# Two heads per attention step, and packed projection tiles, in a two-layer streaming encoder

## The diff under test

- Projection of the mixer: indexer key and sparse key share one tile ("kk"), whose halves ScalarE copies into both halves of the two key buffers. The rotary key moves into free columns of the tile of sparse values and indexer weights; the repeated and half-swapped rotary keys are made from it by two products with constant selection matrices. 27 projection pieces instead of 30. The weights of the stick-breaking values come in four loads instead of two.
- Attention: a step is a head pair and a query block (17 steps instead of 34 units for each attention). Scores, biases, maxima, transposes and copies take two heads at once; there are three probability buffers of two heads. ScalarE scales the probabilities by the inverse sums before they are transposed. The values are multiplied with V as the weight and the transposed probabilities as the moving operand, so that the output comes out transposed, the two heads in the two halves of the partitions; the output transposes and the division go.
- The selection of the sample's block (block 4) stands behind the stick-breaking branch on VectorE.

```diff
-PC_MIX = 30 + 48 + 8
+N_IN = 27
+PC_MIX = N_IN + 48 + 8
...
-UNITS = [(p, s, e) for p in range(4) for s in range(NBLK) for e in range(2)] + [(4, 4, 0), (4, 4, 1)]
-N_UNIT = 2 * len(UNITS)
+STEPS = [(p, s) for p in range(4) for s in range(NBLK)] + [(4, 4)]
+N_STEP = len(STEPS)
...
-    t = ["kI"] + [f"qI{i}" for i in range(4)] + ["kC", "vw", "v0", "v1"]
+    t = ["kk"] + [f"qI{i}" for i in range(4)] + ["vw", "v0", "v1"]
...
+    t += [f"kA{i}" for i in range(4)] + [f"vA{i}" for i in range(4)] + ["pad"]
...
-FILLS = [[(0, 16), (16, 32), (32, 48), (48, 60), (60, 72)]] * 6 + [[(0, 24), (24, 48), (48, 60), (60, 72)]] * 2
+FILLS = [[(0, 16), (16, 32), (32, 40), (40, 48), (48, 60), (60, 72)], [(0, 24), (24, 48), (48, 60), (60, 72)]] * 4
...
+V_CHUNKS = 4
+LATE_TILES = TILES[8:12] + TILES[14:27]
...
+        probs = [region(14320, 2, 512), region(30280, 2, 512), region(31304, 2, 512)]
+        probT = [region(15344, 2, 512), region(16368, 2, 512)]
...
+        def step_of(l, c, q):
+
+            return (2 * l + c) * N_STEP + q
...
+        def copy_probs(eng, copy, l, c, q):
+
+            n, b = step_of(l, c, q), step_of(l, c, q) % 2
+            eng.wait_ge(S["pt_done"], n + 4)
+            eng.wait_ge(S["pv_done"], n + 1)
+            tiles = key_tiles(STEPS[q][1])
+            full = P * sum(t[1] == P for t in tiles)
+            ins = copy(probT[b][:, :, 0:full], PS[:, 2:4, 0:full])
+            for _, m, at, _ in tiles[full // P:]:
+                ins = copy(probT[b][0:m, :, at:at + P], PS[0:m, 2:4, at:at + P])
             ins.then_inc(S["pt_copied"], 1)
...
-                for i in range(15, 30):
-                    name = TILES[9 + i - 11]
-                    split_tile(name, u_h, u_lo, IN_PIECES[i][0], IN_PIECES[i][1])
+                    tile_span(l, f"qC{p // 4}", u_h, u_lo, IN_PIECES[10 + p // 4], 12 * (p % 4), 12 * (p % 4) + 12)
+                for i, name in enumerate(("kr", "krs")):
+                    tile(name, [(cst[64:96, 6 + i, :], vw_f[64:96, 0:TOK])])
+                for name in LATE_TILES[4:]:
+                    split_tile(name, u_h, u_lo, *IN_PIECES[PIECE_OF[name]][:2])
...
+                    if c == 0 or q == 0:
+                        pe.wait_ge(S["probs_ready"], step_of(l, c, q) + 2)
+                    else:
+                        pe.wait_ge(S["bias_ready"], step_of(l, c, q))
...
+                def transposes(q):
+                    n = step_of(l, c, q)
+                    pe.wait_ge(S["norm_ready"], n + 1)
+                    pe.wait_ge(S["pt_copied"], n + 2)
                     alone(pe)
+                    for e in range(2):
+                        for _, m, at, _ in key_tiles(STEPS[q][1]):
+                            ins = nc.tensor.transpose(PS[0:m, 2 + e, at:at + P], probs[n % 3][:, e, at:at + m], ident)
                     ins.then_inc(S["pt_done"], 1)
 
+                def values(q):
+
+
+                    p, s = STEPS[q]
+                    n, g = step_of(l, c, q), 5 * (2 * l + c) + p
+                    pe.wait_ge(S["pt_copied"], n + 3)
+                    if s in (0, 4):
+                        pe.wait_ge(S["branch_out"], g + 1)
                     if s == 4:
                         alone(pe)
                     tiles = key_tiles(s)
+                    for hp in range(1 if s < 4 else 4):
+                        for t, (_, m, at, vt) in enumerate(tiles):
+                            for e in range(2):
+                                h = 2 * p + e if s < 4 else 2 * hp + e
+                                hv = DH * h if c == 0 else 0
+                                if s < 4:
+                                    cols, pt = slice(P * s, P * s + P), probT[n % 2][0:m, e, at:at + P]
+                                else:
+                                    i = at + NEW * (h % 4)
+                                    cols, pt = slice(NEW * hp, NEW * hp + NEW), probT[n % 2][0:m, h // 4, i:i + NEW]
+                                ins = mm(PS[DH * e:DH * e + DH, 4 + g % 2, cols], V[0:m, vt, hv:hv + DH], pt,
+                                         start=t == 0, stop=t == len(tiles) - 1, skip_group_check=True)
                     ins.then_inc(S["pv_done"], 1)
 
-                def turn_pair(p):
-                    q = 5 * c + p
-                    pe.wait_ge(S["heads_normed"], q0 + p + 3)
-                    pe.wait_ge(S["branch_out"], q0 + p + 2)
-                    alone(pe)
-                    if p < 4:
-                        for s in range(NBLK):
-                            ins = nc.tensor.transpose(PS[:, 5, P * s:P * s + P], OT[:, q % 2, P * s:P * s + P], ident)
-                    else:
-                        for e in range(2):
-                            ins = nc.tensor.transpose(PS[0:DH, 5, P * e:P * e + P], OT[:, q % 2, DH * e:DH * e + DH], ident)
-                    ins.then_inc(S["ot_done"], 1)
+                def dense(i):
                     fill, a, b = FILL[i]
                     m = KD * c + fill
                     if a == 0:
                     if a == 48:
                         pe.wait_ge(S["gate_out"], l * N_MERGE + m + 2)
                     merge_span(l, m, 3, a, b)
+
+                if c == 0:
+                    pe.wait_ge(S["sb_out"], l * 5 + 5)
+                for i in range(N_STEP + 3):
+                    if i < N_STEP:
+                        scores(i)
+                    dense(2 * i)
+                    if 2 <= i < N_STEP + 2:
+                        transposes(i - 2)
+                    dense(2 * i + 1)
+                    if i >= 3:
+                        values(i - 3)
 
...
-                to_keys("kI", kI)
+                u = evac("kk")
+                for r, dst in ((0, kI), (DH, kC)):
+                    for e in range(2):
+                        to = dst[DH * e:DH * e + DH]
+                        A(to[:, 0:HALF], PS[r:r + DH, 2 * u, 0:HALF], ACT.Copy)
+                        A(to[:, HALF:SEQ], PS[r:r + DH, 2 * u + 1, 0:SEQ - HALF], ACT.Copy)
+                        ins = A(to[:, KEY_NEW:NKEY], PS[r:r + DH, 2 * u + 1, SEQ - HALF:HALF], ACT.Copy)
+                ins.then_inc(vacated[u], 1)
...
-                to_keys("kC", kC)
...
+                def softmax(q):
+                    n, b, w = step_of(l, c, q), step_of(l, c, q) % 2, keys(STEPS[q][1])[1]
+                    x = probs[n % 3]
+                    act.wait_ge(S["bias_ready"], n + 1)
+                        act.wait_ge(S["pt_done"], n + 1)
+                    for e in range(2):
+                        ins = A(x[:, e, 0:w], PS[:, e, 0:w] if c == 0 else x[:, e, 0:w], ACT.Exp,
+                                scale=SCALE_A if c == 0 else 1.0, bias=nbias[:, b, e:e + 1], accum_out=sums[:, b, e:e + 1])
+                    ins.then_inc(S["probs_ready"], 1)
+
+                def normalise(q):
+                    n, b, w = step_of(l, c, q), step_of(l, c, q) % 2, keys(STEPS[q][1])[1]
+                    act.wait_ge(S["rinv_ready"], n + 1)
+                    act.wait_ge(S["probs_ready"], n + 3)
+                    for e in range(2):
+                        ins = A(probs[n % 3][:, e, 0:w], probs[n % 3][:, e, 0:w], ACT.Copy, scale=rinv[:, b, e:e + 1])
+                    ins.then_inc(S["norm_ready"], 1)
+
+                def out_pair(p):
+                    g = 5 * (2 * l + c) + p
+                    act.wait_ge(S["pv_done"], step_of(l, c, min(4 * p + 3, N_STEP - 1)) + 3)
+                    if p < 4:
+                        A(dst[:, p, 0:SEQ], PS[:, 4 + g % 2, :], ACT.Copy).then_inc(S["branch_out"], 1)
+                        A(dst[:, :, SEQ:TOK], PS[:, 4 + g % 2, 0:P].rearrange("p (a b) -> p a b", a=4),
+                          ACT.Copy).then_inc(S["branch_out"], 1)
+
+                def dense(i):
+                    fill, _, b = FILL[i]
+                    if b == 48:
+                        gate(l, KD * c + fill)
+                    if b == 72:
+                        branch(l, KD * c + fill)
+
+                for i in range(N_STEP + 3):
+                    if c <= i < N_STEP + c:
+                        softmax(i - c)
+                    if c == 0 and 1 <= i <= N_STEP:
+                        normalise(i - 1)
+                    dense(2 * i)
+                    if c == 1 and 2 <= i < N_STEP + 2:
+                        copy_probs(act, lambda o, x: A(o, x, ACT.Copy), l, c, i - 2)
+                    if c == 1 and 1 <= i <= N_STEP:
+                        normalise(i - 1)
+                    dense(2 * i + 1)
+                    if i >= 6 and i % 4 == 2:
+                        out_pair((i - 6) // 4)
+                out_pair(4)
...
-                select(l, 4, 3)
                 dve.wait_ge(S["rows_ki"], 16 * (l * 2 + 2))
                 branch_b(l)
-                select_last(l, 3, 4)
+                select_last(l, 3, 3)
+                select(l, 4, 4)
...
+                def inverse(q):
+                    n, b = step_of(l, c, q), step_of(l, c, q) % 2
```

(146 more changed lines are left out.)

162 lines of the change are left out of this document (43 added, 119 removed).

## The program it belongs to

```python
u = rmsnorm(x, mix_pre_gain[l])                     # D_MODEL 1024
(q_lat, kv_lat, k_r, q_b, k_b, v_b, q_c, k_c, v_c, q_i, k_i, w_i, g_a, g_b, g_c) = split(u @ w_in[l])
# widths 384, 256, 32, 512, 512, 512, 512, 64, 64, 512, 64, 8, 1024, 1024, 1024
# A: latent attention, 8 heads of 64 + 32 rotary, chunk-causal
s = (q_nope @ k_nope + q_rope @ k_rope) * 96 ** -0.5
o_a = softmax(where(chunk_visible, s, -inf)) @ v
# B: stick-breaking attention, 8 heads of 64, causal
# C: indexer -> top-k keys, 8 query heads on one key head of 64, with relative bias
score = sum_h(relu(q_i @ k_i) * w_i)                # per query
_, sel = top_k(score, k)
o_c = softmax(q_c @ k_c[sel] * 64 ** -0.5 + bias) @ v_c[sel]
merged = sigmoid(g_a) * (o_a @ w_br[0]) + sigmoid(g_b) * (o_b @ w_br[1]) + sigmoid(g_c) * (o_c @ w_br[2])
x = x + rmsnorm(merged @ w_o[l], mix_post_gain[l])
```

## The kernel as it stood

| | |
|---|---|
| median of 3 runs | 3258.82 us (3257.35 to 3259.65) |
| profiled execution, its own time | 3259.87 us |
| span in the profile | 3258.1 us |
| TensorE matmul (PE) busy | 3078.2 us, 94% |
| TensorE weight load (PEld) busy | 2855.6 us, 88% |
| VectorE (DVE) busy | 1546.2 us, 47% |
| ScalarE (ACT) busy | 958.5 us, 29% |
| GpSimd (POOL) busy | 1067.7 us, 33% |
| mean granted TensorE clock, share of full speed | 0.982 |
| DMA | 255.48 MB, mean 78 GB/s |

### Profiler output for the unedited kernel

One profiled execution on the slowest core, in us unless ns is written; L12 is line 12 of the kernel. 1 busy time (PEld: TensorE's weight loads), 2 busy tenths in 40 slices (PEclk: granted clock), 3 DMA queues, 4 the chain that ended last, 5 costly groups with the idle time before them and its releaser, 6 DMA issues. The chain is left out here.

```text
span 3258.1 us, 54238 instructions
## 1 busy us (share of the span) xinstructions
PE 3078.2 (94%) x22974; PEld 2855.6 (88%) x22974; DVE 1546.2 (47%) x1857; ACT 958.5 (29%) x1519; POOL 1067.7 (33%) x499
## 2 busy tenths in 40 slices
PE   8999979999999989999899999799999899899997
PEld 7999977956878979999899999679578789899997
DVE  4554242862355446553265532338533554555523
ACT  3222233362333232222232222332623332322221
POOL 3434323312222323343333433333022324244332
PEclk9999989999999999999999999899999999999998
DMA  6221232112111222222212212312021113222221
GB/s 177 86 82 67 88 122 82 69 45 66 41 54 55 89 93 78 90 82 72 105 65 90 86 63 97 123 69 80 21 75 40 62 41 104 85 81 90 78 81 63
DMA packets 43103, 255.48 MB, mean 78 GB/s; under 512 B 6048, under 2 KB 6144, under 8 KB 26048
## 3 DMA queue, kind: packets, MB, share of 16 engines
q1 hardware_dynamic: 37008, 235.64, 20.3%
q0 software_dynamic: 5840, 17.50, 2.0%
q10 hardware_dynamic: 96, 0.08, 0.0%
HBM read 237.34 MB, written 15.85 MB: 78 GB/s over the span
## 5 line engine op out<-in xcount | busy, mean ns | idle before, releaser
L424 POOL TENSOR_TENSOR ring_r<-ring,piece_h 128x1024 fp32r<-128x1024 f32 (+1 forms) x240 | 630.7, 2630 | 1019.3 <-ACT piece_h L1118 1019.3
L424 POOL TENSOR_TENSOR ring_r<-ring,piece_m 128x1024 fp32r<-128x1024 f32 (+1 forms) x172 | 366.5, 2135 | 909.9 <-ACT piece_m L1118 909.7
L1118 ACT ACTIVATE piece_h<-ring 128x1024 fp32r<-128x1024 f32 (+1 forms) x240 | 274.7, 1146 | 1147.4 <-PE PS L626 1138.6
L621 PE MATMUL PS<-uT_r,piece_h 128*128 128x272 f32 x2688 | 555.1, 288 | 6.1 <-DVE sq L1520 6.1
L621 PE MATMUL PS<-u_l,piece_h 128*128 128x272 f32 x2688 | 554.9, 288 | 0.0
L626 PE MATMUL PS<-uT_r,ring_r 128*128 128x272 f32 x3328 | 449.9, 287 | 0.0
L626 PEld LDWEIGHTS PS<-uT_r,ring_r 128*128 128x128 f32 x3328 | 429.6, 188 | 0.0
L621 PEld LDWEIGHTS PS<-uT_r,piece_h 128*128 128x128 f32 x2688 | 421.8, 188 | 7.0 <-ACT piece_h L1118 7.0
L621 PEld LDWEIGHTS PS<-u_l,piece_h 128*128 128x128 f32 x2688 | 419.4, 188 | 0.0
L621 PE MATMUL PS<-act_l,piece_h 128*128 128x272 f32 x1408 | 292.1, 289 | 0.0
L621 PE MATMUL PS<-act_h,piece_h 128*128 128x272 f32 x1408 | 291.5, 288 | 0.0
(11 more groups left out here) (248 smaller groups left out, 4715.0 us busy)
## 6 DMA issues: line engine op xcount, KB each, us to landing
ring<-in_w_up SPq DMA_DIRECT2D x88, 1024.0 KB, 4.7
ring<-in_w_dn SPq DMA_DIRECT2D x64, 704.0 KB, 4.1
ring<-in_w_mg SPq DMA_DIRECT2D x48, 768.0 KB, 4.4
ring<-in_w_in SPq DMA_DIRECT2D x24, 1024.0 KB, 4.8
ring<-in_w_out SPq DMA_DIRECT2D x8, 1024.0 KB, 4.8
x_spill<-xT SPq DMA_DIRECT2D x2, 2176.0 KB, 8.9
xT<-x_spill SPq DMA_DIRECT2D x2, 2176.0 KB, 9.1
ring<-in_w_vb SPq DMA_DIRECT2D x4, 1024.0 KB, 4.8
```

The lines of the kernel that those rows point to most:

```text
L424: nc.gpsimd.tensor_tensor(ring_r[:, ch[0] % NSLOT, at:at + n], w, hi, ALU.subtract).then_inc(S["w_low"], 1)
L621: mm(PS[:, 2 * u + b, 0:HALF], w, x[k][:, HALF * b:HALF * b + HALF], start=first and k == 0 and n == 0, stop=False)
L1118: A(buf[:, hs, 0:n], ring[:, ch % NSLOT, at:at + n], ACT.Copy).then_inc(S["w_high"], 1)
```

## On the chip

The kernel now needs 1.1% less time.

The changed kernel took 3223.43 us (median of 4 runs, 3222.79 to 3224.47) against 3258.21 us: a ratio of 0.9894, 95% interval 0.9878 to 0.9909, 34.8 us less. The forecast was 3207 us, 51 us less, with a range of 3178 to 3233 us.

A forecast was written before the change was run, and what follows sets the result against it. The prediction took TensorE, busy for 94% of the span, as the bound, plus any wait the change creates. Its terms -31 - 18 - 8 - 10 - 10 + 27 gave -50 us, 3209 us, taken as 3207, range 3178 to 3233 us.

The forecast's parts named there:

- Attention, forecast -46 us: Two-head attention: large value products -18, smaller ones -8, output transposes -10, waits and batched transposes -10 us.
- the values with V as the weight: Attention's value matmuls: 640 large records fall from 137 to 109 ns each, -18 us; the sample's smaller ones -8.
- the output transposes that vanish: Attention: the transposes of the outputs are no longer needed, -10 us.
- fewer waits with a little from the batched transposes: Attention: half of the 15.6 us of waits ahead of the values goes, batched transposes add a little; together -10 us.
- The moved selection, forecast +27 us: VectorE: selection delays rotary query reads by 16 us, stalling TensorE about 13 to 14 us in each layer; +27 us.
- The packed tiles, forecast -31 us: Projection: three 6.1 us tiles fall out per layer, 36.7 us; selection products and longer evacuation return about 6; net -31.
- The rival: Attention scores: one pair of banks waits for a two-head chain, 68 steps lose 1.2 us each, +82 us; slower 0.04.

## Review

### Why the prediction was right on the whole, and where its size was off

The forecast was 3207 us, 51 us less; measured were 3223.43 us, 34.8 us less than the 3258.21 us of before (ratio 0.9894, 0.9878 to 0.9909). The direction and the range (3178 to 3233 us) held. The main cause of the gain is the attention in steps of two heads: put alone into the kernel before, it took 3213.14 us, 45.5 us less. The main cost is the selection of the sample's block on VectorE, moved behind the stick-breaking branch: with it alone put back in front, the changed kernel took 3196.63 us, 26.8 us less. The packed tiles alone gave 15.0 us (3243.68 us).

- **Attention, forecast -46 us: right in sum, not in its terms.** Alone it measured -45.5 us. The forecast had the values with V as the weight (-18 us for the large products, -8 for the small ones), the output transposes that vanish (-10), and fewer waits with a little from the batched transposes (-10).
  - The waits alone made up their term: inside the attentions TensorE's idle time fell from 16.1 to 12.2 us in the first layer (138.29 + 137.59 us less 259.79 busy, and 129.31 + 122.35 less 239.42) and from 17.4 to 11.1 us in the second, 10.2 us in all.
  - The term of the values was too small. The group of the large value products fell from 87.8 to 49.1 us for 640 records, 77 ns each instead of the 109 ns taken from the stick-breaking values. Those come in runs of four records that take 0.44 us, the depth of the pipeline included; in the longer runs of the new form (16 records take 1.09 us, 8 take 0.66) a further record costs 54 ns, where it cost 110 before.
  - The transposes of the probabilities, a little in the forecast, went from 61.3 to 48.9 us, and the 9.9 us of the main output transposes went as forecast.
  - The busy times of groups that follow each other closely overlap: these three lost 61.0 us, while TensorE's busy time in the attentions fell by 20.4 and 18.3 us in the two layers. Only the run with this part alone gives its worth.
  - That the sum came out so close is partly luck. In that run's profile the attentions are 24.1 and 27.1 us shorter, 5 us more than forecast, and the FFNs, which the change doesn't touch, take 4.7 us longer: 2393 of their matmul records come in 300 us, where 2400 came before. The cause of that is open.
- **Why the new value products are faster.** Their weights are 64 columns wide instead of 128, and two heads write the two halves of the output partitions; no run separates the two. In the trace their records start in pairs, 7 ns apart (so do those of the stick-breaking values), and those of the old form one by one, 110 ns apart. That products into different column groups of the array run at once is also what the Trainium skill states (TensorE: Matmul & The Clock Gate, "Part 3: Packing small matmuls"); the pairs of this trace agree with it.
- **The moved selection, forecast +27 us: right.** Before, VectorE had waited 0.39 us for TensorE at the first read of the rotary queries, so it had no slack there. The selection takes some 16 us; TensorE finishes one more tile and then waits 12.3 and 12.5 us, 24.8 us in both layers, and putting it back gave 26.8 us. The forecast had all of it as waiting, 13 to 14 us in each layer; up to the first attention the layers took 14.0 and 14.9 us longer than with the selection in front, and what goes beyond the waits lies in a stretch at a lower clock (granted 0.90 from 740 to 790 us, 1.00 with the selection in front). Its old place was free: with the selection there VectorE still waits 7.23 us for the branch's first exponential.
- **The packed tiles, forecast -31 us: this step failed, by half.** Three tiles of 6.0 us less in each layer (four in a row took 24.0 us before), 36 us in both, is what the count of matmuls says. The forecast let 6 us of it come back, for the selection products and the longer copying; 21 us did (36 less 15.0). The profile of the packed tiles alone shows 19.5 us of it in the input projections:
  - The shared tile is copied by 12 short activations in 3.0 us, where 3 took 0.9 us, and this lies just where TensorE waits for the unit: 3.75 us instead of 1.53, 4.4 us in both layers.
  - The two selection products take 2.8 us in each layer, 0.55 us of it a wait: 5.7 us.
  - The rest is the lower of the two clocks (1.2 GHz), for which the forecast had no term. The high part of the tile behind the wait takes 5.64 us instead of 4.12, 3.0 us in both layers; the tile behind the products is slow too, 3.3 us in both; and the stretch from the projection of the stick-breaking values to the products is 1.6 and 1.1 us longer, with a granted clock of 0.96 and 0.94 over the indexer, where it was 1.00. Together 9 us. The last 2.7 of them may be chance, since such stretches come and go between profiles.

  These make 19.1 of the 19.5 us. The other 1.5 us lie outside the input projections, and the times of four runs (3238.68 to 3245.84 us) don't give them more closely. In the whole change the same places are slow, but not each time: the tile behind the wait takes 5.62 us in one layer and 6.85 in the other, the one behind the products is slow in one layer only, and the indexer's stretch took 41.96 us instead of 40.24 in the second.
- **The rival, each step of the attention slower by 1.2 us and 3289 us in the end: didn't happen.** The wait for the one pair of score banks is there (15.6 us in 11 places, all in the attention that adds the bias), but the 15.6 us of waits ahead of the values went, and the attentions are 24.2 and 24.6 us shorter.
- **The clock behind the shared tile: explained by the longer wait, which was only half right.** With the copies of the shared tile split between ScalarE and VectorE the wait fell from 3.74 to 2.25 us, but the kernel gained only 3.3 us (3220.12 us): the slow stretch came all the same, 0.85 us further on. With the selection products over 128 rows instead of 32 the tile behind them ran at the full clock in both layers of the profile, where with 32 rows it is slow in six of eight cases; but the clock fell elsewhere, and the time shows no gain (3222.24 us, 3217.56 to 3225.53). What brings the clock down in these places stays open.

### What to carry to other kernels

Before work is moved on an engine that looks half idle, look up whether its next result is waited for: an engine at 47% busy had 21.9 us free ahead of a branch and not half a microsecond behind it, and 16 us of work moved from one to the other cost 26.8. When matmuls are saved by packing, count what the packing adds at the hand-over (copies, short products), since there the tensor engine has no other work, and the slower clock that can follow; here 21 of 36 us came back, 4 in a longer wait, 6 in short products and 9 in stretches at the lower clock. Don't take the price of a record from short runs: 109 ns stood in runs of four, and a further record in a longer run cost 54. Where one operand is narrow, make it the weight and pair two such products in the two halves of the output partitions: the same 640 records fell from 87.8 to 49.1 us.

### What the hardware showed

- After a wait of 1.53 us the next tile began at the full clock; after waits of 2.25 and 3.74 us a stretch at the lower clock followed in both cases (high part 5.63 and 5.62 us, against 4.12). In the kernel with the shorter wait it didn't begin at once but in the fourth pair of matmuls: TensorE had been busy again for 0.85 us when the clock fell (0.6 us in the second layer). So the fall isn't tied to the end of the wait. Nor does the length of the wait alone decide: ahead of the projection of the values in the first layer TensorE waits 2.06 us in both the kernel before and the changed one, and a slow stretch follows only in the former; and behind 3.00 us of waiting ahead of the indexer the kernel before ran at the full clock in both layers (granted 1.00 from 533.5 to 573.8 us).
- The slow stretches lie at different places in otherwise equal stages: this projection took 33.0 us in the first layer before and 31.7 us in the changed kernel, at granted clocks of 0.95 and 1.00, with the same instructions:

```profile
500.00:533.00 33.00, 30.03 (x125) 24.08 (x125) 0.00 (x0) 7.39 (x13) 10.48 (x5) 0.95 0.11 40
```

```profile
500.00:533.00 33.00, 28.79 (x127) 23.06 (x127) 0.00 (x0) 8.37 (x15) 11.48 (x5) 1.00 0.40 130
```

A difference of 1 to 2 us in one stage of one profile is thus not a gain of that stage. The Trainium skill (TensorE: Matmul & The Clock Gate, "What's actually happening") says as well that the point of the transition varies from run to run; these two stretches, one slow for a part and one not, agree.
